# The last two output slabs of a convolution stage, and the last down slab of a feed-forward block, multiplied as unsplit fp32 in a two-layer decoder trunk

### What is the reference?

```python
for i in range(2):
    ff1 = swiglu(x, ffn_w_gate[i, 0], ffn_w_up[i, 0], ffn_w_down[i, 0])
    x = layer_norm(ALPHA * x + 0.5 * ff1, ln_g[i, 0], ln_b[i, 0])
    if i == 0:
        mix = ...          # window attention and spatial gating
    else:
        gate_b, gate_c, z = split(x @ w_in, 3)
        zp = pad(gate_c * z)
        y = sum(conv_w[t] * zp[:, t:t + s] for t in range(3))
        mix = (gate_b * y) @ w_out
    x = layer_norm(ALPHA * x + mix, ln_g[i, 1], ln_b[i, 1])
    ff2 = swiglu(x, ffn_w_gate[i, 1], ffn_w_up[i, 1], ffn_w_down[i, 1])
    x = layer_norm(ALPHA * x + 0.5 * ff2, ln_g[i, 2], ln_b[i, 2])
    x = x + (p[i] @ ple_w_proj[i]) * sigmoid(x @ ple_w_gate[i])
```

### Which lines change?

Slabs 129 and 130 (the last two of the convolution's output) and 163 (the last down slab of the last feed-forward) are no longer split but multiplied in fp32 by unsplit activations of 64 tokens. Ahead of the first of these slabs, ScalarE copies both halves of the packed sums, and a product of TensorE with rows of the identity adds their low rows to the high ones; ScalarE's copy of the low rows and VectorE's addition before the statistics are gone. VectorE now splits slabs 131 to 133 before the statistics of the first of the two packed norms (131 before), and 164 and 165 before those of the second (164 before). It normalises the first half in two quarters. The warming products ahead of the turns go from 38 to 17 and from 20 to 1; those after them from 14 to 14 and 8. In the last norm one part of the embedding's product moves between the first turns and the others.

```diff
-    DIRECT = {FIRST["q", 0], FIRST["up", 0, 1], FIRST["ple_gate", 0], FIRST["up", 1, 0], FIRST["conv_in", 1]}
+    DIRECT = {FIRST["q", 0], FIRST["up", 0, 1], FIRST["ple_gate", 0], FIRST["up", 1, 0], FIRST["conv_in", 1],
+              FIRST["mix_out", 1] + 2, FIRST["mix_out", 1] + 3, FIRST["down", 1, 1] + FT // 2 - 1}
...
+        last_inner = conv_y[:, 0:2, 0:OWN]
...
-        IDLE_BANK, BETWEEN_TURNS, AFTER_TURN, WARM_START = 0, 3, 14, 26
-        BEFORE_TURN = {(0, 1): 19, (0, 2): 1, (1, 0): 19, (1, 1): 38, (1, 2): 20}
+        IDLE_BANK, BETWEEN_TURNS, WARM_START = 0, 3, 26
+        AFTER_TURN = {(1, 1): 14, (1, 2): 8}
+        BEFORE_TURN = {(0, 1): 19, (0, 2): 1, (1, 0): 19, (1, 1): 17, (1, 2): 1}
...
                 if g == "O":
-                    for h, (signal, count) in enumerate(((half_summed, i + 1), (slab_used, last + 1))):
+                    low_last = last - (2 if which == 1 else 1)
+                    for h, (signal, count) in enumerate(((low_summed, which), (slab_used, low_last + 1))):
                         act.wait_ge(signal, count)
-                        nc.scalar.activation(fold[0:OWN, h * HALF:(h + 1) * HALF], bank[banks[g][h]][OWN:2 * OWN, :],
-                                             ACT.Copy).then_inc(low_copied, 1)
+                        nc.scalar.activation(low_rows[:, h, :], bank[banks[g][h]][:, :], ACT.Copy).then_inc(low_copied, 1)
+                    split_to(last + (4 if which == 1 else 3))
                 deviation(g, i)
                 normalise(g, i, 1, banks)
-                if g == "O":
-                    split_to(last + 3)
...
-                split_to(last + (1 if g == "O" else 3 if which == 2 else 2))
+                split_to(last + (4 - which if g == "O" else 3 if which == 2 else 2))
...
-                    if g == "O":
-                        dve.wait_ge(low_copied, QUADS * PACKED.index((layer, which)) + h + 1)
-                        link(nc.vector.tensor_tensor(sums(g, banks, h), bank[banks[g][h]][0:OWN, :],
-                                                     fold[0:OWN, h * HALF:(h + 1) * HALF], ALU.add))
-                    elif h == 0:
+                    if h == 0:
                         dve.wait_ge(half_summed, i + 1)
...
-                    normalise(0, HALF).then_inc(normed_ready[g][0], 2)
-                    if which == 2:
-                        split_to(last + 2)
-                    dve.wait_ge(x_turned[g], 3 * i + 2)
+                    for p in range(2):
+                        normalise(p * QUARTER, QUARTER).then_inc(normed_ready[g][0], 1)
+                    dve.wait_ge(x_turned[g], 3 * i + 1)
                     scale_tile(0)
                     scale_tile(1).then_inc(xT_ready[g][0], 2)
+                    dve.wait_ge(x_turned[g], 3 * i + 2)
...
+            def whole_slab(n, own, banks, folded, final):
+
+                pe.wait_ge(loaded[SLOT[n]], 16 * SLOT_LOAD[n])
+                for h in range(QUADS):
+                    if folded is not None:
+                        pe.wait_ge(low_copied, QUADS * folded + h + 1)
+                        nc.tensor.matmul(bank[banks[h]][0:OWN, :], ident_r[:, OWN:2 * OWN], low_rows[:, h, :],
+                                         start=False, stop=False, skip_group_check=True)
+                    for kk in range(2):
+                        c = slice(kk * D + h * HALF, kk * D + (h + 1) * HALF)
+                        last = nc.tensor.matmul(bank[banks[h]][0:OWN, :], own(kk), raw[SLOT[n]][:, c], start=False,
+                                                stop=final and kk == 1, skip_group_check=True)
+                    if final and h == 0:
                         last.then_inc(half_summed, 1)
                 last.then_inc(slab_used, 1)
...
+                pe.wait_ge(inner_hi, count + FJOBS)
+                whole_slab(down0 + slabs, lambda kk: last_inner[:, kk, :], DOWN_BANKS["O"], 1, True)
...
-                for d in range(4):
-                    if d % 2 == 0:
-                        pe.wait_ge(conv_lo, d // 2 + 1)
-                    packed_slab(out + d, d, 4, OUT_BANKS[1])
+                pe.wait_ge(conv_lo, 1)
+                for d in range(2):
+                    packed_slab(out + d, d, 2, OUT_BANKS[1])
...
+                pe.wait_ge(conv_ready, 2)
+                for d in (2, 3):
+                    whole_slab(out + d, lambda kk: conv_y[:, 2 * d + kk, HALO:MAIN], OUT_BANKS[1], 0 if d == 2 else None, d == 3)
...
-                    embedding_products(layer, ((0, 0), (1, 0), (0, 1), (1, 1)))
-                    norm(layer, 2)
+                    embedding_products(layer, ((0, 0), (1, 0), (0, 1)))
+                    norm(layer, 2, lambda: embedding_products(layer, ((1, 1),)))
```

More of the change, by code:

```diff
@@ L228, in build_program @@
         conv_y, conv_t = spatial["E"], spatial["M"]
-        fold, whole = conv_c, conv_cz
+        last_inner = conv_y[:, 0:2, 0:OWN]
         ple_s, ple_t = conv_c, conv_cz
@@ L266, in build_program @@
         half_summed, main_summed = sem("half_summed"), sem("main_summed")
-        low_copied = sem("low_copied")
+        low_summed, low_copied = sem("low_summed"), sem("low_copied")
         var_ready = {g: sem(f"var_ready_{g}") for g in "EM"}
@@ L305, in build_program @@
         FIRST_DOWN_BANKS, DOWN_BANKS = {"E": (4, 5), "M": (6, 7)}, {"M": (1, 3), "O": (3, 5)}
-        FIRST_X_BANKS, X_BANKS = {"E": (0, 0, 1), "M": (2, 1, 3)}, {"M": (7, 6, 2), "O": (7, 7, 2)}
+        FIRST_X_BANKS, X_BANKS = {"E": (0, 0, 1), "M": (2, 1, 3)}, {"M": (7, 6, 2), "O": (7, 6, 2)}
         ADDED_BANKS = (7, 2)
@@ L385, in sums @@
         def sums(g, banks, h):
-            return whole[0:OWN, h * HALF:(h + 1) * HALF] if g == "O" else bank[banks[g][h]][0:TOK[g], :]
+            return bank[banks[g][h]][0:TOK[g], :]
         def inner_places(layer, half, j):
@@ L580, in inner_high @@
                     dst, _, src = inner_places(layer, half, j)
-                    nc.scalar.activation(dst, src, ACT.Copy).then_inc(inner_hi, 1)
+                    nc.scalar.activation(dst if j < FJOBS - 1 else last_inner, src, ACT.Copy).then_inc(inner_hi, 1)
                 for j in range(FJOBS + 1):
@@ L741, in conv_mixer @@
                 copy_out(conv_b, 1, 6, n0 + 11, b_ready)
-                split_to(out + 2)
-                high(1)
+                split_to(out + 3)
                 warm(ACT.Sqrt)
-                split_to(out + 3)
             def embedding(layer):
@@ L939, in packed_ffn @@
                 split_to(FIRST["down", layer, half] + 4)
-                inner_low(FJOBS - 1)
             def statistics(g, parts):
@@ L1032, in norm @@
                     pair_low(1)
-                    split_to(last + (3 if which == 2 else 2))
+                    split_to(last + 3)
                 else:
@@ L1056, in norm @@
                         low(quad(x_lo, h, "E"), quad(x, h, "E"), quad(x_hi, h, "E"), x_lo_ready["E"][h])
-                split_to(last + (2 if g == "O" else 3))
+                split_to(last + 3)
             def rotate(dst, src, g, heads, signal):
@@ L1182, in gate_out @@
                                                    op0=ALU.mult, op1=ALU.mult).then_inc(conv_ready, 1)
-                    dve.wait_ge(conv_hi, h + 1)
-                    low(pack_lo[:, k, :], y[:, :, HALO:MAIN], pack_hi[:, k, :], conv_lo)
+                    if h == 0:
+                        dve.wait_ge(conv_hi, 1)
+                        low(pack_lo[:, k, :], y[:, :, HALO:MAIN], pack_hi[:, k, :], conv_lo)
                 split_to(n0 + 5)
@@ L1361, in packed_slab @@
                     if d == slabs - 1 and h == 0:
+                        last.then_inc(low_summed, 1)
+                last.then_inc(slab_used, 1)
+            def whole_slab(n, own, banks, folded, final):
[10 more added lines that the diff above has]
+                    if final and h == 0:
                         last.then_inc(half_summed, 1)
@@ L1507, in packed_ffn @@
                     packed_x_slab(n0 + 2 * j + 1, 1, PACKED_UP_BANK[j % 3], refresh if j == 0 else None)
-                for d in range(FT // 2):
+                slabs = FT // 2 - 1
+                for d in range(slabs):
                     pe.wait_ge(inner_lo, count + d + 1)
-                    packed_slab(down0 + d, d, FT // 2, DOWN_BANKS["O"])
+                    packed_slab(down0 + d, d, slabs, DOWN_BANKS["O"])
                     if d == 0:
@@ L1539, in norm @@
                     turn_x("O", 3 * layer + which, X_BANKS)
-                    keep_warm(AFTER_TURN)
+                    if between is not None:
+                        between()
+                    keep_warm(AFTER_TURN[layer, which])
                 else:
```

### What did one profiled run look like?

How to read it: one execution, slowest core, us unless ns; L and a number is a source line. 1 busy time by engine, 2 the same in 40 slices (tenths; PEclk the granted TensorE clock), 3 DMA queues, 4 the chain that set the end, 5 groups by cost and what they waited for, 6 DMA issues and landing times.

```text
span 609.2 us, 7930 instructions; the slowest of 8 cores (604.3 to 609.2 us)
## 1 busy us (share of the span) xinstructions
PE 581.2 (95%) x3115; PEld 426.2 (70%) x3115; DVE 484.9 (80%) x522; ACT 412.5 (68%) x484; POOL 7.9 (1%) x14
## 2 busy tenths in 40 slices
PE   8999999999999989999999899999999988888996
PEld 8999999999977746556655455656565575555663
DVE  2759877764368878889888698989779999899895
ACT  3756566552358766777874767777757579799774
POOL 1002000000000010000000000000000000000000
PEclk9999999999999999999999999999999999799999
DMA  8989999956569656999999999999999999999930
GB/s 241 329 274 317 332 334 318 324 209 219 212 232 325 211 198 199 313 328 342 346 335 346 330 337 344 338 345 331 324 345 349 337 342 323 331 339 347 344 115 19
DMA packets 27254, 180.10 MB, mean 296 GB/s; under 512 B 4813, under 2 KB 5135, under 8 KB 5585
## 3 DMA queue, kind: packets, MB, share of 16 engines
q1 hardware_dynamic: 27217, 179.59, 87.7%
HBM read 179.31 MB, written 0.26 MB: 295 GB/s over the span
## 4 chain that ended last, share of the span: by engine, by line
PE 65%; DVE 17%; ACT 8%; SPq 4%; DMA 3%; issue 2%; ACTq 0%; DVEq 0%
DVE w_lo L789 13%; PE bank L1230 12%; PE bank L1231 12%; PE bank L1232 12%; PE bank L1452 8%; PE bank L1409 5%; ACT w_hi L465 5%; PE bank L1454 4%; SPq L412 3%; DMA started<-starts 3%; PE bank L1411 2%; PE bank L1521 2%; PE bank L1367 2%; PE bank L1239 1%; PE bank L1315 1%
## 5 line engine op out<-in xcount | busy, mean ns | idle before, releaser
L789 DVE TENSOR_TENSOR w_lo<-raw,w_hi 128x2048 fp32r<-128x2048 f32 x162 | 366.3, 2287 | 40.8 <-ACT w_hi L465 40.0
L465 ACT ACTIVATE w_hi<-raw 128x2048 fp32r<-128x2048 f32 x162 | 304.6, 1908 | 11.8 <-PE bank L1232 8.9
L1230 PE MATMUL bank<-w_hi,x_parts 128*66 128x512 f32 (+3 forms) x268 | 106.4, 397 | 1.0 <-DVE w_lo L789 1.0
L1452 PE MATMUL bank<-x_parts,w_hi 128*128 128x388 f32 x352 | 103.5, 364 | 1.3 <-DVE w_lo L789 0.9
L1231 PE MATMUL bank<-w_lo,x_parts 128*66 128x512 f32 (+3 forms) x268 | 103.7, 387 | 0.0
L1232 PE MATMUL bank<-w_hi,x_parts 128*66 128x512 f32 (+3 forms) x268 | 103.7, 387 | 0.0
L1454 PE MATMUL bank<-x_parts,w_lo 128*128 128x194 f32 x352 | 89.3, 254 | 0.0
L1452 PEld LDWEIGHTS bank<-x_parts,w_hi 128*128 128x128 f32 x352 | 66.4, 189 | 2.1 <-DVE w_lo L789 1.4
L1454 PEld LDWEIGHTS bank<-x_parts,w_lo 128*128 128x128 f32 x352 | 67.3, 191 | 0.0
L1230 PEld LDWEIGHTS bank<-w_hi,x_parts 128*66 128x66 f32 (+1 forms) x268 | 37.6, 140 | 25.3 <-DVE w_lo L789 3.1
L1232 PEld LDWEIGHTS bank<-w_hi,x_parts 128*66 128x66 f32 (+1 forms) x268 | 37.3, 139 | 23.4
(11 more groups left out here) (183 smaller groups left out, 591.1 us busy)
## 6 DMA issues: line engine op xcount, KB each, us to landing
raw<-weights SPq DMA_DIRECT2D x169, 1024.0 KB, 15.8
x<-xT SPq DMA_DIRECT2D x1, 776.0 KB, 8.0
sgu_gain<-sgu_gb SPq DMA_DIRECT2D x1, 512.0 KB
spatial_E<-sgu_wT SPq DMA_DIRECT2D x1, 264.0 KB
outT<-x SPq DMA_DIRECT2D x2, 128.0 KB, 2.0
spatial_M<-sgu_wT SPq DMA_DIRECT2D x1, 136.1 KB
p_raw<-pT SPq DMA_DIRECT2D x1, 132.0 KB
cst<-consts SPq DMA_DIRECT2D x1, 68.0 KB
```

The lines of the kernel that those rows point to most:

```text
L465: nc.scalar.activation(w_hi[:, ring(n), :], raw[SLOT[n]][:, :], ACT.Copy).then_inc(hi_ready, 1)
L789: nc.vector.tensor_tensor(w_lo[SLOT[n]][:, :], raw[SLOT[n]][:, :], w_hi[:, s, :].bitcast(F32), ALU.subtract).then_inc(lo_ready, 1)
L1230: nc.tensor.matmul(out, a_hi, w_hi[:, ring(n), c], start=start, stop=False)
L1452: nc.tensor.matmul(bank[b][:, 0:2 * WIN], w_hi[:, f % RING, c], x_parts[:, k, :, :].rearrange("p s t -> p (s t)"), start=(k == 0), stop=False)
```

### How long did it take before?

| what | value |
|---|---|
| time, median of 3 runs | 610.12 us (609.18 to 625.88) |
| profiled execution: its own time | 611.06 us |
| profiled execution: span of the slowest core (5) | 609.2 us |
| spans of the 8 cores | 604.3 to 609.2 us |
| mean granted TensorE clock of the cores | 0.991 to 0.997 |
| TensorE matmul, VectorE, ScalarE busy | 95%, 80%, 68% |
| VectorE `w_lo`, one slab (line 789) | 2287 ns, x162, 366.3 us |
| ScalarE `w_hi`, one slab (line 465) | 1908 ns, x162, 304.6 us |
| chain that ended last, by engine | PE 65%, DVE 17%, ACT 8% |

### What did the forecast say?

The prediction took VectorE to bound the kernel from slab 127 on, with transfers setting nothing. It summed 5.5 + 0.5 + 2 = 8 us, from 610.1 to 602 us, with a range of 598 to 606.5.

### Faster or slower?

The kernel needs nearly the same time, 0.21% more.

The changed kernel took 610.58 us (median of 12 runs) against 609.40 us for the kernel before beside it: a ratio of 1.0021, 95% interval 1.0012 to 1.0030. It is 1.2 us slower, where 8 us faster was forecast. The ratios leave out executions in which one die ran long at a lower clock. The same changed kernel, timed later, came out at 0.9957. The difference between the two timings accounts for some 4 of the 9 us by which the forecast was missed; the rest was missing in both.

What follows compares the result with a forecast made beforehand.

Steps and rivals of the forecast that it cites:

- VectorE bounds the kernel from slab 127 on: VectorE is busy 19.74 of 20 us in the up slabs and nearly full until the down slabs end.
- the transfers set nothing: From slab 127 on, the DMA share is 1.00, but slabs landed long before they are split, so transfers set nothing.
- the first site: Slabs 129 and 130 unsplit, at the first packed norm: 5.5 us of some 6.2 removed, arriving at the last norm.
- TensorE's 7 us and VectorE's 7 us: First site: two unsplit slabs on TensorE and splitting 131 to 133 on VectorE each take about 7 us; neither waits long.
- The second site: Slab 163 unsplit and the last norm: about 0.5 us ahead of the deviation and about 2 us at the turns.
- Ahead of the deviation: Last norm: slab 163 leaves VectorE but 165 takes its place before the statistics, so only about 0.5 us is won.
- the turns without 20 warming products: Last norm: the turns no longer wait for 20 warming products (2.58 us), which gives about 2 us.
- The strongest way to a slower time: Clock falls to 1.2 GHz in both norms; unsplit slabs and first up slabs take twice as long: about 612 us.

Runs made afterwards that it cites:

- the first half of the change alone: Changed kernel with slabs 129 and 130 unsplit, but slab 163 and the whole last norm as in the kernel before: 0.9949, 3.1 us faster; timed again, 0.9948.
- the second half: Timed alone: slab 163 unsplit and the last norm as changed, slabs 129 and 130 split as in the kernel before: 0.9981, 1.2 us faster.

### Why was the prediction wrong?

The main cause of the measured outcome has two parts. First, in the timing that gave 610.58 us, slabs 164 and 165 of the weight stream landed later than the changed kernel wanted them. It wants them earlier than the kernel before did, because VectorE and ScalarE have less to do. ScalarE waited up to 4.4 us for them; the copies of the low rows stood behind them in its order, so TensorE waited up to 4.3 us ahead of the last unsplit slab, and on three of the eight cores its clock fell in that wait or right behind it. The same program timed later, with slab 164 landing 2.6 us earlier in the mean of the cores, took 0.9957 of the kernel before instead of 1.0021, which is 3.9 us. Second, even so it was only 2.6 us faster where 8 were forecast: the first half of the change alone gave 3.1 us of 5.5, and the second half gave nothing measurable on top of it.

That late slabs cost these 3.9 us rests on the traces of the two timings, one execution each: on the cores at full clock the stretch up to the last norm's aggregate was 24.0 us plus TensorE's wait, to 0.2 us. No run delayed the slabs, or sped them up where they were late. With half of each of twelve earlier slabs left out of the transfers the changed kernel took 0.9938 and the kernel before 1.0001, but where these were timed no slab came late with full transfers either.

- *VectorE bounds the kernel from slab 127 on.* Right up to 560 us (19.67 of 20 us busy on core 4 after the change). With VectorE relieved it was no longer so from 570 us on: 7.86 of 10 us, against 9.68 before.
- *The slots hold slabs that landed long before they are split, so the transfers set nothing.* This is the step that failed first, for 3.9 us. Nothing waits for a landing in this part of the kernel before, but the slabs had not landed long before: in its trace slab 165 had landed 0.2 to 5.5 us before ScalarE began on it, and slab 164 1.7 to 6.9 us. The DMA share is 1.00 from 270 to 580 us, so landings can't move earlier, and on some cores this slack was smaller than the 2.3 us that the first site gives. On core 4 of the changed kernel slab 164 was rounded at 575.01 us after a wait of 1.86 us, slab 165 at 578.60 us after 1.67 us.
- *The first site (slabs 129 and 130 unsplit) gives 5.5 us of the 6.2 removed.* This term of the sum failed too: the direction was right and the size off. With that half alone the kernel was 3.1 us faster (0.9949). In the trace it gives 2.3 us on every core up to the first product of the feed-forward; up to some 1 us more on the slowest core comes behind that, together with a shorter fall of the clock in the feed-forward. In the stretch up to that product VectorE's instructions add up to 25.2 us instead of 31.0, 5.8 us less. But its waits of over 0.5 us grew from 0.9 to 4.5 us: 1.30 and 1.03 us for the unsplit products, 0.58 us for ScalarE, and 1.61 us for a high part that couldn't be made, as the ring of 4 was full of slabs split ahead. The prediction counted TensorE's 7 us and VectorE's 7 us as equal; they were 7.8 and 6.7, and TensorE began 1.9 us after VectorE. It didn't look at the ring at all.
- *The second site (slab 163 unsplit, and the last norm) gives 2.5 us.* This term was too large as well. Alone it gave 1.2 us (0.9981). Ahead of the deviation nothing was won (24.0 us for 23.8 from the last product to the aggregate, 0.5 forecast); the turns without 20 warming products gave 1.6 us for 2 forecast (aggregate to the last low part of the norm, 7.5 to 5.9 us); and the rest up to VectorE's last instruction grew from 10.8 to 11.1 us to 11.3. On top of the first half it gave nothing measurable: 0.9957 with both halves, 0.9948 with the first alone, on one chip, where slabs were still up to 1.6 us late on some cores. Where no slab was late, a core gained 0.8 to 1.1 us by it.
- *The strongest way to a slower time is a fall of the clock with fewer warming products.* The clock did fall in an unsplit slab, but in the wait for the late copies; on the five cores where it stayed at 1.00 the warming products were just as few. On core 4 the slab took 7.3 us instead of 4.5. The Trainium skill, "TensorE: Matmul & The Clock Gate", section "HAM oscillation — how this bites in real kernels", tells of a clock that falls while TensorE waits for transfers, so that what follows runs at the lower of its two rates; the trace agrees, 3.68 us for four rows on core 4 after 3.39 us of waiting against 1.93 on core 6. Its cost by itself was not isolated: warming products in the wait were tried, but only where no slab was late, or by under 2 us.
- Moving the low-row copies ahead of slabs 164 and 165 on ScalarE was tried only where no slab was late. There it cost 3 us of the stretch, and the kernel took 0.9991, since VectorE splits both ahead of the statistics and then idled 4.64 us for their high parts. The two orders belong together, and changing both was not tried.

What stays open is why the slabs landed 2.6 us later in the first comparison. The chip of that run isn't known. The changed kernel itself doesn't seem to be the reason: in the trace of the kernel before slab 164 landed at 572.6 to 575.9 us, no earlier than the 571.8 to 575.0 us of the changed one.

### What carries over to other kernels?

When a stream of transfers is saturated, its last landings are a fixed timetable. Before taking work off the engines, work out for each slab near the end how long it has lain in its slot when it is first wanted: this slack, and not the fact that nothing waits today, says how much the change can give before the transfers set the time. A change that uses the slack up turns into a gamble on the transfers, and this one came out at 1.002 and at 0.996 on two occasions. Don't queue a copy that another engine waits for behind work that waits for a transfer, and when work is pulled ahead of a wait, count the depth of every ring it passes through.

### What was not expected of the hardware?

- Two comparisons of one program, each with a narrow interval (1.0012 to 1.0030 and 0.9938 to 0.9976), don't overlap. The cores' transfer rates from 480 to 570 us were 334 to 338 GB/s in the trace of the one and 337 to 340 in that of the other. An estimate from these: a rate lower by 1% over the 310 us in which the transfers are full is 3 us at the end of the stream, and the whole gain was 2.6 us.
- A wait of 2.4 us ahead of slab 163 cost core 2 its clock (0.83 from 580 to 590 us; 3.63 us for four rows) and left core 0 at 1.00 (1.93 us) in the same execution. Waits of 3.4 and 4.3 us cost it on both cores that had them. This is one execution.
